# Projections of the two recurrent mixers: native fp32 matmuls on the weights in the ring, in place of three fp32r products of leading parts and rests

## What was changed

In both recurrent mixers the leading parts and rests are gone. The norm writes `hT` in float32 directly. TensorE takes each chunk from the ring as it lands, runs one native fp32 matmul for each of the 8 input tiles, and frees a slot when it takes up the chunk after it. ScalarE no longer makes copies of the chunks, GpSimd makes no rests. The first block's split mixer and all feed-forward parts keep their form.

```diff
-        SPLIT2 = [{"name": f"split{2 + l}", "h_lo": h_hi[:, :, T:TC], "hi": over(f"mix{2 + l}_w_hi", arena_at + 4 * s2, [P, 2, CHUNK]),
-                   "lo": [over(f"mix{2 + l}_w_lo0", arena_at + 4 * (ARENA - CHUNK), [P, CHUNK]),
-                          over(f"mix{2 + l}_w_lo1", arena_at + 4 * (s2 + 2 * CHUNK), [P, CHUNK])]} for l in range(2)]
-        assert s2 + 4 * CHUNK <= ARENA
...
         def pe_mix2(pe, l):
-            S2 = SPLIT2[l]
-
             def tiles(chunks, width=P):
                 for _ in range(chunks):
-                    w = pe_split_next(pe, S2)
-                    pe_split_tile(pe, S2, w, 0, P, T, width < P)
-                    pe_split_tile(pe, S2, w, P, width, T)
+                    w = by_k(stream.next(pe))
+                    pe_tiles(pe, w, KD, [(0, P, T), (P, width, T)], lambda k, n: hT[:, k, 0:n], width < P)
                 return w
 
+            def rows(w, c, width):
+                pe_rows(pe, w, KD, c, width, T, lambda k, tt: hT[:, k, tt * P:(tt + 1) * P])
+
             w = tiles(1, 24)
-            pe_split_rows(pe, S2, w, P + 16, 8, T)
+            rows(w, P + 16, 8)
             tiles(EARLY)
...
             tiles(12 - EARLY)
-            pe_split_rows(pe, S2, pe_split_next(pe, S2), 0, CH, T)
+            rows(by_k(stream.next(pe)), 0, CH)
...
         def act_mix2(act, l):
             def tiles(first, n):
                 for t in range(first, first + n):
                     r = slice(0, 24 if t == MV else P)
-                    if t % 2 == 0:
-                        act_first(act, SPLIT2[l], 1 if t == MV - 1 else t // 2 + 2)
                     act_out(act, fs[r, t, :], rows=r, width=T)
 
-            act.wait_ge(h_made, plan[f"split{2 + l}"]["h"])
             tiles(MV - 1, 2)
...
-                act_norm(act, T, None, SPLIT2[l])
+                act_norm(act, T, None)
...
-                vec_norm(v, T, None, f"nm_{l}", SPLIT2[l])
+                vec_norm(v, T, None, f"nm_{l}")
...
             for l in range(2):
-                pool_rest(g, SPLIT2[l], 14)
-
                 g.wait_ge(v_g, g.next(v_g))
```

More of the change, by code:

```diff
@@ L2050, in _ @@
                 ffn(T, F2)
-                splits_from(pe, f"split{2 + l}")
                 pe_norm(pe, T)
```

## The program it belongs to

```python
for l in range(DEPTH):                                    # DEPTH = 2
    x = x + 0.5 * swiglu_2(rmsnorm(x, ffn1_norm[l]), ffn1_w_gate[l], ffn1_w_up[l], ffn1_w_down[l])
    h = rmsnorm(x, mix_norm[l])
    p_a, p_b, p_c = _split(h @ w_in[l], (A_IN, B_IN, C_IN))      # layer 1 adds 16 more columns
    r, k, v, w_lo, a_lo, g_lo = _split(shift_lerp(p_a, rwkv_mu[l]), A_SLAB)
    ...
    o_a = rwkv7_mixer(r, k, v, w_lo, a_lo, g_lo, ...)
    o_b = dsa_mixer(q_b, c_b, iq_b, ik_b, iw_b, ...)
    o_c = retention_mixer(q_c, k_c, v_c, g_c)
    x = x + jnp.concatenate([o_a, o_b, o_c], axis=-1) @ w_out[l]
    x = x + 0.5 * swiglu_2(rmsnorm(x, ffn2_norm[l]), ffn2_w_gate[l], ffn2_w_up[l], ffn2_w_down[l])
```

## Where the time went without the edit

| | |
|---|---|
| median of 3 runs | 3687.42 us (3680.09 to 3687.55) |
| profiled execution, time / span | 3679.37 us / 3677.6 us |
| PE busy | 3346.3 us (91%) |
| DVE busy | 1709.1 us (46%) |
| ACT busy | 1296.1 us (35%) |
| POOL busy | 196.3 us (5%), 53 instructions |
| mean granted TensorE clock | 0.939 |
| PE share of the chain that ended last | 82% |

### One profiled run, no edit

The page is one execution under the profiler, slowest core; times in us unless marked ns, Lnnn a source line. Parts: engine busy times, 40 slices in busy tenths (PEclk is TensorE's granted clock), DMA queues, the critical chain, the costliest instruction groups (busy, mean ns, idle before and its releaser), DMA issues.

```text
span 3677.6 us, 52012 instructions
## 1 busy us (share of the span) xinstructions
PE 3346.3 (91%) x21112; PEld 2756.8 (75%) x21112; DVE 1709.1 (46%) x2245; ACT 1296.1 (35%) x1878; POOL 196.3 (5%) x53
## 2 busy tenths in 40 slices
PE   5999989998999899999999999988689999786898
PEld 3787757554888688876537999977579999775698
DVE  2232358663333433333544555537645555375454
ACT  3222243553222322223234444443234443431343
POOL 0000022000000000000000000043000000430000
PEclk8999989999999999999989999989699999885999
DMA  6433411562222122212203444531025455210253
GB/s 269 172 126 137 173 57 68 186 227 80 93 101 91 69 103 92 101 71 103 80 1 137 177 158 173 182 115 59 1 104 183 149 183 181 106 59 1 93 182 115
DMA packets 60544, 437.30 MB, mean 119 GB/s; under 512 B 6608, under 2 KB 7888, under 8 KB 8016
## 3 DMA queue, kind: packets, MB, share of 16 engines
q1 hardware_dynamic: 59216, 424.70, 31.8%
q10 hardware_dynamic: 864, 5.80, 0.4%
q0 software_dynamic: 288, 4.29, 0.3%
HBM read 433.72 MB, written 1.05 MB: 118 GB/s over the span
## 4 chain that ended last, share of the span: by engine, by line
PE 82%; DVE 11%; ACT 4%; issue 1%; DMA 1%; POOL 0%; DVEq 0%; ACTq 0%; SPq 0%
PE bankV L522 27%; PE bankA L522 27%; PE bankA L455 7%; PE bankA L369 5%; PE bankV L455 4%; PE bankV L878 3%; PE bankA L901 2%; DVE arena L789 2%; PE bankA L890 1%; ACT arena L317 1%; DVE arena L417 1%; PE bankV L1558 1%; DVE arena L425 1%; DMA ring<-in_stream 1%; DVE arena L793 1%
## 5 line engine op out<-in xcount | busy, mean ns | idle before, releaser
L400 DVE TENSOR_TENSOR w_lo<-ring,w_hi 128x2048 fp32r<-128x2048 f32 x264 | 605.2, 2292 | 879.0 <-ACT w_hi L394 872.9
L394 ACT ACTIVATE w_hi<-ring 128x2048 fp32r<-128x2048 f32 x264 | 503.9, 1909 | 502.0 <-PE bankA L522 416.1
L522 PE MATMUL bankA<-h_hi,w_lo 128*128 128x256 f32 (+2 forms) x1408 | 472.7, 336 | 54.4 <-DVE h_lo L434 54.3
L522 PE MATMUL bankA<-h_lo,w_hi 128*128 128x256 f32 (+2 forms) x1408 | 463.1, 329 | 0.0
L522 PE MATMUL bankA<-h_hi,w_hi 128*128 128x256 f32 (+2 forms) x1408 | 462.9, 329 | 0.0
L522 PE MATMUL bankV<-h_hi,w_lo 128*128 128x256 f32 (+2 forms) x1408 | 456.1, 324 | 0.8 <-DVE w_lo L400 0.8
L522 PE MATMUL bankV<-h_hi,w_hi 128*128 128x256 f32 (+2 forms) x1408 | 454.3, 323 | 0.0
L522 PE MATMUL bankV<-h_lo,w_hi 128*128 128x256 f32 (+2 forms) x1408 | 454.3, 323 | 0.0
L522 PEld LDWEIGHTS bankA<-h_hi,w_lo 128*128 128x128 f32 (+1 forms) x1408 | 273.1, 194 | 99.6 <-issue 53.6
L522 PEld LDWEIGHTS bankA<-h_hi,w_hi 128*128 128x128 f32 (+1 forms) x1408 | 274.4, 195 | 21.4
L522 PEld LDWEIGHTS bankA<-h_lo,w_hi 128*128 128x128 f32 (+1 forms) x1408 | 274.9, 195 | 19.4
(11 more groups left out here) (271 smaller groups left out, 5176.1 us busy)
## 6 DMA issues: line engine op xcount, KB each, us to landing
ring<-in_stream SPq DMA_DIRECT2D x404, 1024.0 KB, 4.8
shared<-in_tab POOLq DMA_DIRECT2D x1, 2144.0 KB, 11.3
xT<-in_xT ACTq DMA_DIRECT2D x1, 2048.0 KB, 21.5
arena<-in_bias POOLq DMA_DIRECT2D x1, 2048.0 KB, 8.3
pk<-in_pack ACTq DMA_DIRECT2D x1, 1617.0 KB, 8.1
shared<-in_tab ACTq DMA_DIRECT2D x1, 1280.0 KB, 23.9
out<-hT SPq DMA_DIRECT2D x1, 1024.0 KB, 4.5
const<-in_const ACTq DMA_DIRECT2D x1, 449.0 KB, 11.3
```

Source lines behind the costliest of these rows:

```text
L394: act.eng.activation(w_hi[:, sp % 2, :], ring[:, c % WEIGHT_SLOTS, :], ACT.Copy).then_inc(hi_made, 1)
L400: v.eng.tensor_tensor(w_lo[:, sp % 2, :], ring[:, c % WEIGHT_SLOTS, :], w_hi[:, sp % 2, :].bitcast(F32), ALU.subtract).then_inc(used[c % W ...
L522: ins = pe.eng.matmul(out, l[wc], r, start=start and q == 0, stop=stop and q == 2)
```

## Forecast, written ahead of the run

The projections' chain runs mostly through TensorE, broken by VectorE work and waits for parts. Low-rank products about 6 us sooner plus 3.5 us in the second group give some 9 us a layer, 18 in both: 3669 us, range 3657 to 3682.

## On the chip

New time over old: 0.9962, so close to no change.

The changed kernel takes 3670.62 us (median of 18 runs, 3656.91 to 3679.81) against 3683.52 us (3679.93 to 3689.57, 18 runs) before: ratio 0.9962, 95% interval 0.9953 to 0.997, about 14 us less: a gain of 0.4%, small but clear of the interval. The profiled execution of the changed kernel took 3665.42 us with a span of 3663.6 us, that of the kernel before 3679.37 us.

The account below looks back on a forecast made before the run.

Parts of the forecast that it names:

- the norm ends much earlier: Norm of each recurrent mixer: without copies, rests and VectorE stretches, the first tile ends near 2409 us instead of 2419.
- the token shift shrinks and the low-rank products start sooner: Recurrent mixer: shift from 16.6 to some 7 us, most of TensorE's 7.2 us wait goes, products start 2471.5, not 2477.4.
- The price of the native form: TensorE's projections: native tile 3.45 us against nearer 2.8 split; 26 tiles and two token-major products add about 17 us a layer.
- The second group without waits: Ten tiles and a token-major product behind the low-rank products: natively 41.4 us without waits for parts, instead of 45 us.
- The sum: Both recurrent mixers: 6 + 3.5, some 9 us a layer, 18 us in both; faster 0.80.
- The counter-case: Recurrent mixers: native tile about 7 us at lower clock, VectorE stretches hidden, added 17 us a layer mostly show: 3705 us; slower 0.09.

## Looking back

### Why the prediction was right, and which sizes were off

**The main cause.** The change gains because GpSimd stops subtracting 128x2048 elements 14 times in each recurrent mixer. With these subtractions cut to 8 columns (the rests are then left out), and TensorE still at three fp32r products a tile, the kernel took 3647.5 us, 38 us less than before (ratio 0.9896, 0.9882 to 0.9909). With as many subtractions put back beside the native form, on data that nobody reads, the gain of 14 us was gone (ratio 1.0001, 0.9992 to 1.001). The native form itself is a loss. In steps from run to run: subtractions cut -38 us; ScalarE's copies of the chunks cut as well +1 us, which is nothing within the intervals; TensorE's fp32r products turned into native ones, with almost nothing else changed, +29 us (ratio 0.9898 to 0.9976); the splitting of the norm's output taken away -5 us (0.9976 to 0.9962, at the edge of the noise). Unrounded they add up to -14 us, the result, as steps from one kernel to the other must; what they show is the size of each.

**How GpSimd costs time.** Most VectorE instructions that began while GpSimd was subtracting lasted until it was through: 4.48 us for a norm tile of 0.48, 4.62 for ten columns that take 0.17. The Trainium skill, "SBUF — State Buffer", section "Who interferes with whom", says that a VectorE instruction with two SBUF inputs, or in a 2-port mode, and a GpSimd instruction that reads SBUF exclude each other, and that the later one waits for the whole of the earlier one. The traces agree: the norm tile ended at 2409.86 us, the subtraction that it met at 2409.57. A VectorE instruction with one input did not do this: a reciprocal of 768 columns ran from 2488.58 to 2493.53 us across the start of a subtraction, and neither was longer than elsewhere (4.95 and 4.67 us). Besides, TensorE waited for the rest itself. In the first mixer the kernel with short subtractions was 17.5 us faster: 7.6 us up to the low-rank products, 5.2 us by an earlier ScalarE copy in the projections behind them, both where VectorE had been held up, and 4.7 us because TensorE no longer waited for the subtraction of that chunk. Subtractions put back beside the native form, where TensorE waits for none of them, cost 14 us by the first way alone. How the 38 us divide over both mixers no run shows by itself.

**That the norm ends much earlier: right.** The forecast was a first tile 10 us sooner. Measured from the start of the norm's sum of squares on TensorE, ScalarE takes the first tile after 12.0 us instead of 20.7 in the first mixer, and after 10.4 instead of 20.7 in the second.

**That the token shift shrinks and the low-rank products start sooner: right, but not that most of the wait goes.** The shift, 16.6 us before, was to take 7 and took 7.0. The products were to start about 6 us sooner and start 5.0 us (first mixer) and 10.7 us (second) sooner after the start of the norm's sum. TensorE's wait before them, 7.2 us in the first mixer, was mostly to go and is still 4.4 us. So of the 5.0 us some 2.9 come from the wait, and 2.1 from the last tile ahead of it ending sooner. What is left is ScalarE's own chain behind that tile, two table loads of 1.28 us among it: the shift ends at 2466.7 us, well before the tile at 2473.1. The kernel with short subtractions has the same 4.4 us.

**The price of the native form: right in kind, too high in size.** The forecast was a tile of 3.45 us against 2.8, and 17 us a layer. The tile is exact, as the starts of ScalarE's copies out of PSUM show in the changed kernel, 3.45 us apart:

```profile
2428.19 0.38 ACT L709 ACTIVATE arena<-bankA 128x256 f32<-128x256 f32 x1 [5.07 <-PE bankA L455]
2431.64 0.38 ACT L709 ACTIVATE arena<-bankA 128x256 f32<-128x256 f32 x1 [3.07 <-PE bankA L455]
```

The layer total was 14.2 us between two runs that differ in almost nothing else, the changed kernel with the norm's output split and the fp32r kernel with GpSimd's and ScalarE's work on the chunks cut: 58.9 + 42.3 us against 53.4 + 33.7 us. The 3 us are missing at the start of the layer. The narrow token-major product of 8 columns got cheaper rather than dearer, 3.7 us in its two halves instead of 5.7. Part of that is the clock: the first half ran at full speed in both and took 1.9 us natively and 2.6 us in the split form, the second 1.8 us at full speed and 3.1 us at a granted clock of 0.82. The first tile cost nothing more either: in the native form it was out 14.9 us after the start of the norm's sum, in the split form 16.7. The Trainium skill, "FP8 and Floating Point Precision", section "TensorE Precision Notes", gives true fp32 four passes through the array; the tiles agree roughly: 0.43 us a native matmul of 256 tokens against 2.72 / 24 = 0.113 us for an fp32r one.

**The second group without waits: right.** For the projections behind the low-rank products 41.4 us were forecast instead of 45. They took 42.6 and 41.9 us, against 45.2 and 47.0 before.

**The sum.** 18 us were forecast, 14 measured; the sign, the mechanism and the range hold. That the time itself came out within 2 us of the forecast (3670.6 against 3669) is partly luck: the forecast started from a median of 3687.4 us in 3 runs, and 18 runs gave 3683.5. In the two profiled executions the stretch from norm to last projection is 8.2 and 15.8 us shorter, 24 together, while the span is 14.0 us shorter. The changed kernel came to the first of these stretches 5.0 us later and took 5.6 us more between the first and the second, in code that the change does not touch. The first piece is scatter: over all six profiled kernels, identical up to there, the first stretch began between 2398.68 and 2405.21 us. The second may not be: the kernel before took 597.2 us between the stretches, the other five 600.1 to 602.8. In the 28 us behind the first stretch TensorE's granted clock was 1.00 before and 0.94 in the changed kernel. How much of it belongs to the change stays open.

**The counter-case: half of it happens, and is small.** It was that TensorE sits at its lower clock after the norm and after the wait for the low-rank products, and that VectorE's stretches are hidden. The rows of the stretch behind the norm, of the kernel before and then of the changed one (busy us of PE, PEld, DVE, ACT and POOL, then granted clock, DMA share, GB/s):

```profile
2410.00:2416.00 6.00, 4.00 (x11) 2.55 (x11) 5.11 (x13) 2.86 (x7) 0.00 (x0) 0.50 0.54 175
```

```profile
2410.00:2416.00 6.00, 5.59 (x18) 4.29 (x19) 3.04 (x8) 0.29 (x1) 0.00 (x0) 0.72 0.00 0
```

The first native tile did run partly at the lower level of 1.2 GHz, 0.72 of full speed on average, and took 5.3 us (2410.41 to 2415.71) instead of 3.45. But the split form stood at 0.50 there, and from 2440 to 2475 us the changed kernel has 1.00 against 0.96. Around the low-rank products, from 2475 to 2490 us, both are slow, 0.66 against 0.53; behind them, to 2532 us, the changed kernel has 1.00 against 0.88. The stretches were not hidden, as the 14 us of the subtractions put back show.

**What the prediction did not see.** It added the gains and the price and stopped there. The gains and the price are separate: without GpSimd's subtractions, and with the split form kept, 38 us were gained, the change brought 14. But that run left the rests out, so 38 us is not what a correct kernel would gain. Whether another way of making the rests, on VectorE for example, keeps a part of it was not tried.

### What to carry to other kernels

When VectorE instructions of one shape have a few outliers that all end with a GpSimd instruction, price the GpSimd work by what it stretches and keeps waiting on the critical path, not by its busy share: 28 subtractions, 135 us of work on an engine that was 5% busy, cost 38 us here. Before giving up a cheaper form on the engine that bounds the kernel, test separately whether the helper that serves this form is the real cost; cutting the helper's work to a few columns and leaving all hand-overs in place does that in one run. A gain made of a large saving and a large new cost should be taken apart even when its sum was forecast well.

### What the runs showed of the hardware beyond the forecast

The blocking works in both directions. With the subtractions put back, a scan on VectorE that began at 2514.01 us, before a subtraction at 2514.24, kept its 1.76 us, and the subtraction took 5.97 us instead of 4.66. A small VectorE instruction was held up as long as a large one: in the second mixer before, 16 partitions x 255 elements took 4.83 us, and 0.41 us in the changed kernel. In the run with the subtractions put back one came every 6.9 us, and a row of short dependent instructions met each one: the token shift met three, and grew from 7.0 to 20.0 us.
